# Expert stage of a two-block transformer kernel: two alternating sets of buffers for the experts' down weights, requested before the gate and up weights

## The diff under test

The down units get two sets of four slots. Those of even pairs go to slots 12 to 15 (counted in `e_landed8` to `e_landed11`), those of odd pairs to the four slots that `M_SLOT` names (counted in `m_landed8` to `m_landed11`). As a set is free two pairs later, the down units of pair i+2 are requested when TensorE is done with those of pair i, which is before the gate and up units of pair i+2 are requested; those still wait for the same units of pair i+1. Since slots and semaphores now alternate, SP's loop and TensorE's loop take two pairs per pass: SP seven passes for pairs 2 to 15, TensorE pair 0 by itself, seven passes for pairs 1 to 14, and pair 15 by itself. The requests for pairs 0 and 1 are unchanged, and so are ScalarE's and VectorE's programs.

```diff
--- before.py
+++ after.py
@@ -364,20 +364,36 @@
             for n in range(2, 8):
                 sp.wait_ge(sig("m_used"), n + 1)
                 expert_unit(n, 2 + of_pair(n))
-            with sp.Fori(0, PAIRS - 2) as q:
-                for n in range(PU):
-                    sp.wait_ge(sig("m_used"), q * PU + (PU + n + 1))
+            def down_units(expert, odd, used):
+
+                for n in range(8, PU):
+                    sp.wait_ge(sig("m_used"), used + (n + 1))
                     sp.wait_ge(sig("x_loaded"), 16)
-                    expert_unit(n, q * 2 + (4 + of_pair(n)))
+                    if odd:
+                        expert_unit(n, expert + of_pair(n))
+                    else:
+                        expert_unit(n, expert + of_pair(n), 2 * RING + n - 8, "e_landed")
+
+            def gate_up_units(expert, used):
+
+                for n in range(8):
+                    sp.wait_ge(sig("m_used"), used + (n + 1))
+                    sp.wait_ge(sig("x_loaded"), 16)
+                    expert_unit(n, expert + of_pair(n))
+
+            with sp.Fori(0, PAIRS // 2 - 1) as q:
+                for odd in range(2):
+                    down_units(q * 4 + (4 + 2 * odd), odd, q * (2 * PU) + odd * PU)
+                    gate_up_units(q * 4 + (4 + 2 * odd), q * (2 * PU) + (odd + 1) * PU)
             sp.wait_ge(sig("rounds_ready"), 1)
             nr = sp.value_load(nrounds_i[0:1, 0:1], min_val=0, max_val=ROUNDS - 1)
             with sp.If(nr > 0):
                 with sp.Fori(0, nr) as r:
-                    with sp.Fori(0, PAIRS) as q:
-                        for n in range(PU):
-                            sp.wait_ge(sig("m_used"), r * (PAIRS * PU) + q * PU + ((PAIRS - 1) * PU + n + 1))
-                            sp.wait_ge(sig("x_loaded"), 16)
-                            expert_unit(n, q * 2 + of_pair(n))
+                    with sp.Fori(0, PAIRS // 2) as q:
+                        for odd in range(2):
+                            used = r * (PAIRS * PU) + q * (2 * PU) + (PAIRS - 2 + odd) * PU
+                            down_units(q * 4 + 2 * odd, odd, used)
+                            gate_up_units(q * 4 + 2 * odd, used + PU)
             with sp.Else():
                 sp.nop()
 
@@ -845,12 +861,16 @@
 
             def landed(n, i):
 
-                if 2 <= n < 8:
+                if n >= 2:
                     pe.wait_ge(sig(f"m_landed{n}"), i * 16 + 16)
                 elif isinstance(i, int):
                     pe.wait_ge(sig(f"e_landed{n}"), 16)
                 else:
                     pe.wait_ge(sig(f"m_landed{n}"), i * 16)
+
+            def down_landed(n, twos, odd):
+
+                pe.wait_ge(sig(f"{'m' if odd else 'e'}_landed{n}"), twos * 16 + 16)
 
             def gate_up(e, i):
 
@@ -875,17 +895,17 @@
                     last = pe.transpose(pw[:, GU_BANK[e], c * P:(c + 1) * P], gu[:, c:512:4], ident)
                 last.then_inc(sig("gu_turned"), 1)
 
-            def down(i):
+            def down(twos, odd):
 
                 for j in range(2):
                     for e in range(2):
-                        landed(8 + 2 * j + e, i)
+                        down_landed(8 + 2 * j + e, twos, odd)
                     for cc in range(2):
                         c = 2 * j + cc
                         for half in range(2):
                             for e in range(2):
                                 n = 8 + 2 * j + e
-                                slot = 2 * RING + n - 8 if isinstance(i, int) else M_SLOT[n]
+                                slot = M_SLOT[n] if odd else 2 * RING + n - 8
                                 wt = mring[:, slot, cc * D + half * 512:cc * D + (half + 1) * 512]
                                 last = mm(pw[CAP * e:CAP * (e + 1), 1 - half, :], hid[:, e, c, :], wt, c == 0, c == 3)
                                 if cc == 1 and half == 1:
@@ -910,7 +930,7 @@
                     last = mm(pw[:, 3, T:T + 2], sel[:, t, :, :].rearrange("p e s -> p (e s)"), gate_now[:, t, :], t == 0, t == 1)
                 last.then_inc(sig("selT_psum"), 1)
 
-            def pair(i):
+            def pair(i, twos, odd):
 
                 pe.wait_ge(sig("xg_low"), i + 1)
                 gate_up(0, i)
@@ -929,7 +949,7 @@
                 pe.wait_ge(sig("selT_ready"), i + 1)
                 gather(1)
                 pe.wait_ge(sig("hid_ready"), i * 2 + 2)
-                down(i)
+                down(twos, odd)
 
             zero(acc[:, 2, :])
             zero(acc[:, 3, :])
@@ -939,11 +959,13 @@
             pe.wait_ge(sig("sel_ready"), 1)
             gather(0)
             gather(1)
-            pair(0)
+            pair(0, 0, 0)
             pe.wait_ge(sig("rounds_ready"), 1)
             nr = pe.value_load(nrounds_i[0:1, 0:1], min_val=0, max_val=ROUNDS - 1)
-            with pe.Fori(0, nr * PAIRS + (PAIRS - 1)) as q:
-                pair(q + 1)
+            with pe.Fori(0, nr * (PAIRS // 2) + (PAIRS // 2 - 1)) as q:
+                pair(q * 2 + 1, q, 1)
+                pair(q * 2 + 2, q + 1, 0)
+            pair(nr * PAIRS + (PAIRS - 1), nr * (PAIRS // 2) + (PAIRS // 2 - 1), 1)
             pairs = nr * PAIRS + PAIRS
             pe.wait_ge(sig("y_ready"), pairs * 2)
             scatter(True)
```

## What the kernel has to compute

```python
for e in range(N_EXPERTS):                       # 32
    hid = silu(t @ w_eg[e]) * (t @ w_eu[e])      # gate and up: 1024 x 512 each
    out = out + gates[:, e:e + 1] * (hid @ w_ed[e])   # down: 512 x 1024
```

## Baseline

| | |
|---|---|
| median of 3 runs | 1795.68 us (1794.87 to 1798.68) |
| profiled execution, its own time | 1794.97 us |
| its span, first to last instruction | 1793.2 us |
| TensorE (PE) busy | 1757.3 us, 98% |
| VectorE (DVE) busy | 951.5 us, 53% |
| ScalarE (ACT) busy | 726.6 us, 41% |
| bytes read from HBM | 426.69 MB, of which 192 units of 1 MB (1024 KB) are the experts' weights |
| granted TensorE clock, mean | 0.998 of full speed |

### One profiled run, no edit

How to read it: one execution, slowest core, us unless ns; L and a number is a source line. 1 busy time by engine, 2 the same in 40 slices (tenths; PEclk the granted TensorE clock), 3 DMA queues, 4 the chain that set the end, 5 groups by cost and what they waited for, 6 DMA issues and landing times.

```text
span 1793.2 us, 24685 instructions
## 1 busy us (share of the span) xinstructions
PE 1757.3 (98%) x9806; PEld 1336.4 (75%) x9806; DVE 951.5 (53%) x1243; ACT 726.6 (41%) x1000; POOL 41.4 (2%) x55
## 2 busy tenths in 40 slices
PE   9999999999999999999999999999999999999998
PEld 8886444544444488888988888878888879888886
DVE  6584111111111186656687665766666774676665
ACT  5462111111111163445565444663445445554435
POOL 2000000000000000000000000000000001200000
PEclk9999999999999999999999999999999999999999
DMA  9367899999999965555435555465556544555551
GB/s 287 113 228 306 325 423 422 422 421 423 422 422 422 391 201 188 187 189 167 132 114 183 188 188 188 150 215 188 188 189 195 188 144 157 181 191 189 188 189 62
DMA packets 191206, 428.75 MB, mean 239 GB/s; under 512 B 7292, under 2 KB 145632, under 8 KB 166560
## 3 DMA queue, kind: packets, MB, share of 16 engines
q1 hardware_dynamic: 187952, 418.41, 63.9%
q0 software_dynamic: 3184, 9.36, 1.6%
HBM read 426.69 MB, written 1.05 MB: 239 GB/s over the span
## 4 chain that ended last, share of the span: by engine, by line
PE 88%; DVE 7%; ACT 3%; issue 1%; DMA 1%; DVEq 0%; SPq 0%; POOL 0%
PE pw L513 63%; PE acc L513 22%; DVE wl L1861 1%; DMA raw<-in_w_in 1%; PE pw L875 1%; ACT arena L1628 1%; ACT wh L1301 0%; DVE x L2306 0%; ACT sm L1459 0%; DVE scr L2395 0%; DVE sm L2562 0%; PE pw L908 0%; PE pw L1229 0%; ACT arena L1606 0%; DVE scr L2319 0%
## 5 line engine op out<-in xcount | busy, mean ns | idle before, releaser
L513 PE MATMUL pw<-aa,wh 128*128 128x512 f32 (+1 forms) x2288 | 667.3, 357 | 3.2 <-DVE aa L1871 1.8
L513 PE MATMUL pw<-aa,wl 128*128 128x256 f32 x1864 | 524.1, 281 | 0.0
L1861 DVE TENSOR_TENSOR wl<-raw,wh 128x2048 fp32r<-128x2048 f32 x205 | 463.3, 2297 | 105.9 <-ACT wh L1301 103.2
L513 PEld LDWEIGHTS pw<-aa,wh 128*128 128x128 f32 x2288 | 402.5, 189 | 75.2 <-DVE wl L1861 3.6
L1301 ACT ACTIVATE wh<-raw 128x2048 fp32r<-128x2048 f32 x205 | 382.1, 1907 | 55.9 <-DMA raw<-in_odd_w_in 26.6
L513 PEld LDWEIGHTS pw<-aa,wl 128*128 128x128 f32 x1864 | 353.1, 189 | 1.6
L513 PE MATMUL acc<-wh,aa 128*128 128x512 f32 x1088 | 347.8, 393 | 2.1 <-DVE aa L2400 1.8
L513 PE MATMUL pw<-mring,arena 128*64 128x512 f32 x1520 | 334.9, 595 | 6.2 <-issue 6.2
L513 PEld LDWEIGHTS pw<-mring,arena 128*64 128x64 f32 x1520 | 107.5, 137 | 207.3 <-issue 204.9
L513 PEld LDWEIGHTS acc<-wh,aa 128*128 128x128 f32 x1088 | 204.2, 188 | 48.8 <-DVE aa L2400 3.5
L513 PE MATMUL acc<-wl,aa 128*128 128x512 f32 x544 | 212.0, 390 | 0.0
(11 more groups left out here) (424 smaller groups left out, 1269.7 us busy)
## 6 DMA issues: line engine op xcount, KB each, us to landing
raw<-in_ffn_w_in SPq DMA_DIRECT2D x88, 1024.0 KB, 5.1
mring<-in_w_ed SPq DMA_DIRECT2D x64, 1024.0 KB, 17.1
mring<-in_w_eg SPq DMA_DIRECT2D x63, 1024.0 KB, 16.8
mring<-in_w_eu SPq DMA_DIRECT2D x63, 1024.0 KB, 18.8
raw<-in_ffn_w_out SPq DMA_DIRECT2D x44, 1024.0 KB, 5.0
raw<-in_odd_w_in SPq DMA_DIRECT2D x24, 1024.0 KB, 5.3
raw<-in_w_in SPq DMA_DIRECT2D x12, 1024.0 KB, 10.5
raw<-in_even_w_in SPq DMA_DIRECT2D x11, 1024.0 KB, 5.3
```

The lines of the kernel that those rows point to most:

```text
L513: return pe.matmul(out, lhs, rhs, start=start, stop=stop, skip_group_check=True)
L1861: dve.tensor_tensor(wl[:, u % RING, :], raw[:, u % RING, :], wh[:, u % RING, :].bitcast(F32), ALU.subtract).then_inc(sig(f"{ep}_lo"), 1)
```

## Measured

New time over old: 1.0017, so close to no change.

Against the kernel before, the changed kernel took 1.0017 times as long (95% interval 1.0010 to 1.0024): medians of 1797.81 (without one execution of 3554.64 us, for whose length no run gives a cause) and 1795.2 us. That is 3.0 us by the ratio. The forecast was +3.3 us, and a chance of 0.57 that the change would stay within the 0.2% (3.6 us) that a measurement tells from no change. The profiled execution of the changed kernel took 1799.17 us, with a span of 1797.0.

A forecast was written before the change was run, and what follows sets the result against it. The prediction took the expert stage to end with the weight transfers, at the landing of pair 15's unit 3. Queue order and earlier requests gave +1.7 us, instruction fetches +1.6: +3.3, median 1799.0 us, range 1794.5 to 1802.0.

The forecast's parts named there:

- What bounds the stage: Expert stage: PE bounds pairs 2 to 10; then transfers, with unit 3 of pair 15 setting the end; 7.6 us lost.
- The order of the queue, +9.94: Expert stage's transfers: pair 15's own four down units now land ahead of its unit 3, making it 9.94 us later.
- The hole: Nothing moves between 194 and 198 us; requesting pair 2's down units at about 191.7 closes it; 7.6 us lost there.
- The instruction fetches, +1.6: PE's longer loop and pair 15's own copy: two added instruction packets delay weight transfers, 0.9 plus 0.7 us.
- rival B: PE's doubled loop no longer fits its instruction memory, so every return refetches: some +19 us, 1815; chance 0.06.
- A: Expert stage: PE's waits for transfers vanish and it keeps 28.24 us a pair: -7.6 us, 1788.1; chance 0.07.
- C: Pair 2's down units are requested no earlier, the transfer gap stays: +9.9 us, 1805.6; chance 0.05.
- D: Expert stage: added instruction fetches cost nothing and the transfer queue never runs empty: +0.2 to +2.5 us, 1796 to 1798; chance 0.27.
- my own case: Expert stage: later transfers plus added instruction fetches make the kernel +2.5 to +4.7 us slower; chance 0.55.

The follow-up runs named there:

- the experiment with pair 15 alone: The changed kernel with gate and up units requested before down units for pair 15 only: 403.49 us between scatters of pairs 1 and 15; ratio to before 0.9997.
- the first experiment: The changed kernel with gate and up units requested before down units for pairs 10 to 15: ratio to the kernel before 0.9954.

## Review

### Why the prediction was right, and where it was not

**What bounds the stage.** Right: PE at 28.24 us a pair while it has a lead, then the transfer of unit 3, which the profile lists as "issue". One sentence went too far: that the end is set by the landing of pair 15's unit 3 "and nothing else". It is the last of a row of such landings; the experiment with pair 15 alone earned 1.55 us of the 9.5 that turning six pairs earned.

**The order of the queue, +9.94.** Right: 9.3 us with the hole kept in both kernels, and 9.5 back when the order is turned, where PE's own pace cuts off the rest.

**The hole.** Right in place and cause. Sum of both, for unit 3 of pair 3: forecast 244.9 without the fetches, measured 245.4. The 0.5 us are small delays, the largest at the fourth down unit: it lands 2.79 us after the third (201.88, 204.67), not 2.49.

**The instruction fetches, +1.6.** This is the step that failed: "0.9 for the first, by the only row of its kind", and 0.7 for a second. In the changed kernel the added fetches cost 0.1 us in place of 1.6. From 208 to 593 us and from 618 to 629 us its queues show

```profile
q8 instruction: 2, 0.03, 0.0%
...
q8 instruction: 1, 0.02, 0.9%
```

so two packets came up to the end of the loop's first pass (at 222.87 and 247.42), where I had one, and the next came when unit 7 of pair 15 had long landed (613.2). Unit 3 of pair 3 and that of pair 15 land 357.9 us apart, as before (358.0): nothing was added on the way. The first of the two packets came before unit 3 of pair 3, and the unit beside it lands 0.1 us late (2.56 us after the one ahead of it). The trace shows why. Each unit comes in 16 parts, each counted when it has landed. The first, the third from last, the last but one and the last part of some units of the changed kernel, in us:

```
unit             first   third from last   last but one   last
unit 6, pair 2   221.21       221.75          222.07      222.94
unit 7, pair 2   223.69       224.54          225.41      225.50
unit 4, pair 3   246.06       246.89          247.78      247.87
unit 5, pair 3   248.54       250.05          250.25      250.35
```

After the packet at 222.87 a second part is about as late as the last one (the last but one comes 3.34 us after that of the unit ahead, not 2.49); after the one at 247.42 a third is nearly so. The last part, delayed since the packet at 206.3, moves by 0.1 us more at most, and it alone decides. What I priced was a first lag of an even set of parts; a second one costs only what it lands beyond the first. The two steps in the run with pairs 1 to 15 written out are the other case: there the last part itself moves, by 1.5 and 1.6 us more than the 2.49, while the last but one keeps its pace (247.04, 249.53 and 429.74, 432.22). That the sixteen parts belong to sixteen engines with queues of their own, of which a packet holds up one, fits all of this and was not shown by itself.

**The loop.** It did stay where PE keeps its instructions: three packets up to the end of the first pass over two pairs (206.3, 222.87, 247.42; the first branch back is at 247.2), none in the six passes after it. So rival B is out. The Trainium skill (Runtime: NRT & Kernel Launch, Instruction fetch mechanics) calls the cost of crossing into a new stretch mostly hidden. For PE the trace agrees: in the run with 16 packets it waits seven times between 200 and 627 us (8.6 us in all), and each wait ends within 0.2 us after a unit of weights has landed. So it was the transfers that paid, up to 2.96 us.

**The sum.** +3.3 forecast; the stage gave +2.0. The time's ratio says +3.0 (1.8 to 4.3). The 1.0 between is within that interval's width. The clock dips could fill it if the changed kernel had them oftener: its profiled execution had two and that of before none. Of the six experiments' profiled executions three had both and three none. The mean clocks lean towards it: 7 of the changed kernel's 13 executions are at 0.996 and none lower, of the kernel before's 42 beside the experiments 11 are at 0.996 or lower. The executions of the kernel before that stood beside the changed one have no clock on record, so whether the dips come oftener was not settled. That the total came out so near is in part luck: a fetch term of 1.6 too much stands against a hole priced 0.5 too low and whatever makes up the rest.

**The rivals.** A (7.6 us faster) was right about what the buffers can give, and wrong that this order gives it; the first experiment is rival A come true. C, forced in the experiment with the hole kept, gave +9.3 in the stage, for 9.9. D describes the stage better than my own case does: the added fetches cost next to nothing, and +2.0 lies within its +0.2 to +2.5, as the median of 1797.81 lies within its 1796 to 1798. Its other half did not hold, as the first down unit landed at 196.9 and not at 196.2. Only the total of +3.0 lies in my case's +2.5 to +4.7.

### What to carry to other kernels

Where transfers on one queue set the pace, a request made earlier is a request put ahead of others: count the units that stand ahead of the one whose landing is waited for, not only the time the queue stood empty. Take the free slots to fill a hole early on, and go back to the order of use before the lead is gone; here two calls exchanged for the last six pairs turned +0.17% into -0.46%.

### What the runs showed of the hardware

A packet of instructions that comes in the midst of a full stream of transfers delays one of the 16 parts of a unit. Where it was the part that was last already, the unit came 1.5 and 1.6 us late (4.01 and 4.13 us after the one ahead, with the pairs written out). Where it was another, only what reached beyond the last part showed: 1.0 us at 209.77 in the kernel before, 0.9 at 210.51 in the changed one. The lag lasts (the last part of a unit was 0.99 us behind the last but one at 209.77 in the kernel before, and the first and last part, 0.58 us apart at 206.29 and 1.57 at 209.77, were 1.55 apart at 611.17). But lags on different parts don't add up: 16 packets made 2.96 us at most. And in the profiled executions of four of the eight kernels (changed, order turned from pair 10 on, hole kept, pairs written out) the granted clock fell to 0.50 for 3.4 us shortly after a gap in PE's work, at 631.9 and 1184.8 us in the changed kernel's; in the other four it did not at either place.
